# h rows transposed into the accumulator at the start of a tile instead of loaded again at its end

**Profile.** One profiled execution on the slowest core, in us unless ns is written; L12 is line 12 of the kernel. 1 busy time (PEld: TensorE's weight loads), 2 busy tenths in 40 slices (PEclk: granted clock), 3 DMA queues, 4 the chain that ended last, 5 costly groups with the idle time before them and its releaser, 6 DMA issues.

```text
span 4292.7 us, 52597 instructions
## 1 busy us (share of the span) xinstructions
PE 3536.7 (82%) x18525; PEld 2674.0 (62%) x18525; DVE 2722.5 (63%) x5720; ACT 2294.4 (53%) x4226; POOL 1407.1 (33%) x1160
## 2 busy tenths in 40 slices
PE   8999999996878999795888787898978667667666
PEld 6777676765666668563555666676856555555555
DVE  4677345136899766535764798697544957757744
ACT  4232211025675565755555667456665676666665
POOL 0000000002434333434453344233433445546554
PEclk9999899998989999896788889899988576666666
DMA  2110313348999999999999999999999999999997
GB/s 94 50 36 16 108 69 99 106 121 314 377 397 385 385 395 399 420 397 395 360 368 391 383 405 412 378 402 379 419 402 398 411 416 421 421 421 421 421 418 308
DMA packets 285828, 1386.28 MB, mean 323 GB/s; under 512 B 35287, under 2 KB 92311, under 8 KB 145269
## 3 DMA queue, kind: packets, MB, share of 16 engines
q0 software_dynamic: 158720, 1143.02, 65.7%
q1 hardware_dynamic: 126845, 239.90, 15.7%
HBM read 1353.41 MB, written 29.75 MB: 322 GB/s over the span
## 4 chain that ended last, share of the span: by engine, by line
PE 40%; DMA 25%; DVE 12%; ACT 7%; issue 4%; POOL 1%; SPq 1%; ACTq 0%; DVEq 0%; POOLq 0%
DMA p_ring<-in_peer_uv,p_idx 14%; PE psum L1561 9%; PE psum L2254 9%; DMA group<-in_peer_uv,p_idx 5%; PE psum L1640 4%; DVE p_ring L2332 4%; PE psum L1565 4%; DMA t_w<-in_w_merge 2%; PE psum L1606 2%; DMA t_w<-in_w_query 2%; ACT p_ring L2298 2%; PE psum L2116 2%; PE psum L1154 1%; PE psum L2086 1%; DVE group L2332 1%
## 5 line engine op out<-in xcount | busy, mean ns | idle before, releaser
L2235 POOL DMA_INDIRECT p_ring<-in_peer_uv,p_idx x806 | 982.4, 1219 | 1359.5 <-PE psum L2254 1249.1
L2332 DVE CUSTOM_DVE_ANT_0 p_ring<-p_ring,p_xn 128x1024 f32<-128x1024 f32 x806 | 980.7, 1219 | 524.6 <-DMA p_ring<-in_peer_uv,p_idx 510.5
L2254 PE MATMUL psum<-ident,p_ring 128*128 128x128 f32 x5944 | 1007.5, 327 | 350.0 <-ACT p_ring L2298 349.2
L2254 PEld LDWEIGHTS psum<-ident,p_ring 128*128 128x128 f32 x5944 | 843.2, 170 | 546.6 <-ACT p_ring L2298 459.5
L2298 ACT ACTIVATE p_ring<-p_ring,p_act_w 128x1024 f32<-128x1024 f32 x743 | 853.7, 1149 | 24.4
L2292 ACT ACTIVATE p_gl<-p_hid 128x1 f32<-128x1 f32 x1088 | 217.4, 200 | 984.2 <-DVE p_hid L2332 981.5
L2235 POOL DMA_INDIRECT group<-in_peer_uv,p_idx x282 | 354.7, 1258 | 1009.0 <-DVE p_idx L1930 517.0
L2254 PE MATMUL psum<-ident,group 128*128 128x128 f32 x2112 | 375.1, 337 | 157.4 <-ACT group L2298 157.0
L1561 PE MATMUL psum<-group,t_w 128*128 128x384 f32 (+1 forms) x1344 | 450.4, 479 | 30.3 <-DMA t_w<-in_w_merge 30.3
L2332 DVE CUSTOM_DVE_ANT_0 group<-group,p_xn 128x1024 f32<-128x1024 f32 x282 | 343.1, 1219 | 182.8 <-DMA group<-in_peer_uv,p_idx 182.6
L2254 PEld LDWEIGHTS psum<-ident,group 128*128 128x128 f32 x2112 | 310.9, 175 | 228.4 <-ACT group L2298 205.1
(11 more groups left out here) (342 smaller groups left out, 4581.4 us busy)
## 6 DMA issues: line engine op xcount, KB each, us to landing
t_w<-in_w_merge SPq DMA_DIRECT2D x72, 768.0 KB, 8.3
t_w<-in_w_query SPq DMA_DIRECT2D x45, 576.0 KB, 8.4
group<-in_cache_kT SPq DMA_DIRECT2D x64, 256.0 KB, 11.4
group<-in_cache_v SPq DMA_DIRECT2D x64, 256.0 KB
p_ring<-in_peer_uv,p_idx POOLq DMA_INDIRECT x806, 11.9
t_w<-in_w_conv SPq DMA_DIRECT2D x24, 512.0 KB, 7.3
t_w<-in_w_outs SPq DMA_DIRECT2D x24, 512.0 KB, 7.9
t_w<-in_w_fox SPq DMA_DIRECT2D x24, 512.0 KB, 24.6
```

The source lines that it names most:

```text
L2235: pool.indirect_dma_start(row[g], None, io["peer_uv"], bass.IndirectOffsetOnAxis(ap=idx[:, u, c:c + 1], axis=0)).then_inc(row_loaded[g], 16)
L2254: last = pe.matmul(acc[u][:, k * P:(k + 1) * P], row[given[at][0]][:, D + k * P:D + (k + 1) * P], ident[:, :], start=(c == 0 and k % 4 == ...
L2332: dve.tensor_tensor_reduce(out=row[g][:, 0:D], in0=row[g][:, 0:D], in1=xn[:, u, :], scale=1.0, scalar=0.0, op0=ALU.mult, op1=ALU.add, accu ...
```

**Old kernel.**

- time, median of 3 runs: 4293.4 us (4290.27 to 4294.8)
- span of the profiled execution: 4292.7 us
- PE (TensorE matmul) busy: 3536.7 us, 82%
- DVE (VectorE) busy: 2722.5 us, 63%
- ACT (ScalarE) busy: 2294.4 us, 53%
- gathers' queue (q0): 1143.02 MB, 65.7% of the 16 DMA engines' span
- other transfers (q1): 239.90 MB, 15.7%
- chain of waits that ended last: PE 40%, DMA 25%, DVE 12%, ACT 7%

**Computes.**

```python
h = x + merged @ w_out
xb = rmsnorm(h, norm2_g)
# per row: 8 heads x 16 chosen experts = 128 expert ids eidx, with weights w
hid = einsum('td,thkd->thk', xb, u[eidx])
act = gelu(hid) * w
h = h + einsum('thk,thkd->td', act, v[eidx])
y = rmsnorm(h, final_g)
```

**Change tried.** The h rows of tile t are already in `xn[:, u, :]` before VectorE scales them there. `seed_pe` transposes them by 8 matmuls into `acc[u]` at that time, and VectorE's scaling waits for it (`seeded`); the first slot of the tile then adds to what stands in the accumulator. The load of the h rows at the end of tiles 0 to 7 and their identity matmul are gone; the identity matmul for `v_sum` in tiles 0 and 3 stays. The last tile (whose `xn` is not in this order of rows) still loads its 64 h rows, behind tile 7's store, and TensorE puts them ten slots before the tile's end into the other accumulator, `acc[1]`, where its end then takes place; its copy to `yT` is made in two halves, and ScalarE calls a one-column Sqrt on `warm` behind it. The final norm's Square also waits for the tile before to be stored.

```diff
@@ stage_experts
-        h_in = [s[:, KD:2 * KD, :].rearrange("p c n -> p (c n)") if t == 0 else hbuf for t in range(9)]
+        warm = m.sb("p_warm", [P, 1])
+        y_bank = [acc[t % 2] if t < 8 else acc[1] for t in range(9)]
@@ choose_dve
                 if t < 8:
+                    dve.wait_ge(seeded, after(t + 1))
                     ch(dve.scalar_tensor_tensor(xn[:, u, :], xn[:, u, :], stat[:, t, 1:2], gain2[:, :], ALU.mult, ALU.mult))
@@ finish_sp
-            yield base + 1
-            sp.wait_ge(h_stored, after(32 * (3 * (g + 1) + (g == 2))))
-            if t:
-                sp.wait_ge(stored, after(16 * t))
-            else:
-                sp.wait_ge(idx_ok, after(part_of(1, 0) + 1))
-            sp.dma_start(h_in[t][0:n, :], io["h_scratch"][t * P:t * P + n, :]).then_inc(h_loaded, 16)
             yield base + 18
             sp.wait_ge(y_ok, after(t + 1))
 ...
             sp.dma_start(y, hbuf[0:n, :]).then_inc(stored, 16)
+            if t == 7:
+                sp.wait_ge(h_stored, after(32 * 10))
+                sp.wait_ge(stored, after(16 * 8))
+                sp.dma_start(hbuf[0:NS, :], io["h_scratch"][8 * P:8 * P + NS, :]).then_inc(h_loaded, 16)
@@ finish_act
-            act.activation(yT[:, :, :], acc[u].rearrange("p (k n) -> p k n", k=KD), ACT.Copy).then_inc(yT_ok, 1)
+            if t == 8:
+                for hf in range(2):
+                    act.activation(yT[:, 4 * hf:4 * hf + 4, :], acc[u][:, 512 * hf:512 * hf + 512].rearrange("p (k n) -> p k n", k=4), ACT.Copy).then_inc(yT_ok, 1)
+                act.activation(warm[:, :], keep["eps"][:, :], ACT.Sqrt)
+            else:
+                act.activation(yT[:, :, :], acc[u].rearrange("p (k n) -> p k n", k=KD), ACT.Copy).then_inc(yT_ok, 1)
             yield base + 10
             act.wait_ge(acc_ps, after(t + 1))
-            act.activation(hbuf[0:n, :], acc[u][0:n, :], ACT.Square, accum_out=stat_f[0:n, 0:1]).then_inc(fss, 1)
+            act.wait_ge(stored, after(16 * t))
+            act.activation(hbuf[0:n, :], y_bank[t][0:n, :], ACT.Square, accum_out=stat_f[0:n, 0:1]).then_inc(fss, 1)
+        def seed_pe(pe, t, u):
+            yield choose_at(t, 96) if t else START
+            if t >= 2:
+                pe.wait_ge(y_ok, after(t - 1))
+            pe.wait_ge(xnb_loaded[u], 16 * (t // 2 + 1))
+            for k in range(KD):
+                last = pe.matmul(acc[u][:, k * P:(k + 1) * P], xn[:, u, k * P:(k + 1) * P], ident[:, :], start=(k % 4 == 0), stop=False,
+                                 is_transpose=True, skip_group_check=True)
+            last.then_inc(seeded, 1)
         def finish_pe(pe, t, u, n):
-            yield slots_to(t + 1) + 7
-            pe.wait_ge(h_loaded, 16 * (t + 1))
+            base, to = slots_to(t + 1), y_bank[t]
+            if t == 8:
+                yield base - 10
+                pe.wait_ge(h_loaded, 16)
+                pe.wait_ge(y_ok, after(8))
+                for hf in range(2):
+                    pe.matmul(to[0:n, hf * 512:(hf + 1) * 512], ident[0:n, 0:n], hbuf[0:n, hf * 512:(hf + 1) * 512],
+                              start=True, stop=False, skip_group_check=True)
+            yield base + 7
             pe.wait_ge(yT_ok, after(t + 1))
-            for hf in range(2):
-                pe.matmul(acc[u][0:n, hf * 512:(hf + 1) * 512], ident[0:n, 0:n], h_in[t][0:n, hf * 512:(hf + 1) * 512],
-                          start=True, stop=False, skip_group_check=True)
 ...
             for k in range(KD):
+                if t == 8 and k == 4:
+                    pe.wait_ge(yT_ok, after(t + 2))
                 for part in range(P // n):
 ...
@@ tensor
-                                         start=(c == 0 and k % 4 == 0), stop=(c == slots - 1 and k % 4 == 3), is_transpose=True,
+                                         start=(c == 0 and k % 4 == 0 and t == 8), stop=(c == slots - 1 and k % 4 == 3), is_transpose=True,
 ...
+            Pace(seed_pe(pe, 0, 0)).to(0)
             for t, u, n, slots in tiles():
-                if t >= 2:
+                if t == 8:
                     pe.wait_ge(y_ok, after(t - 1))
+                    last_end = Pace(finish_pe(pe, t, u, n))
 ...
-                    for x in ends + trunk:
+                    for x in ends + trunk + ([last_end] if t == 8 else []) + ([seed] if c and t < 7 else []):
                         x.to(at)
+                    if c == 0 and t < 7:
+                        seed = Pace(seed_pe(pe, t + 1, 1 - u))
```

More of the change, by code:

```diff
@@ L968, in stage_experts @@
                 "s_ps max exp ri diag ta_ps tb_ps ta_ok tb_ok pv o_ok new_ok").split())
-        hg_normed = m.sem("f_hg_normed")
+        hg_normed, seeded = m.sem("f_hg_normed"), m.sem("p_seeded")
         block = m.block()
@@ L1959, in finish_sp @@
             base = slots_to(t + 1)
-            g = t // 3
-            yield base + 1
-            sp.wait_ge(h_stored, after(32 * (3 * (g + 1) + (g == 2))))
-            if t:
-                sp.wait_ge(stored, after(16 * t))
-            else:
-                sp.wait_ge(idx_ok, after(part_of(1, 0) + 1))
-            sp.dma_start(h_in[t][0:n, :], io["h_scratch"][t * P:t * P + n, :]).then_inc(h_loaded, 16)
             yield base + 18
@@ L1993, in finish_pe @@
                 for hf in range(2):
-                    pe.matmul(acc[u][0:n, hf * 512:(hf + 1) * 512], ident[:, :], v_sum[t][:, hf * 512:(hf + 1) * 512],
-                              start=False, stop=False, skip_group_check=True)
+                    pe.matmul(to[0:n, hf * 512:(hf + 1) * 512], ident[:, :], v_sum[t][:, hf * 512:(hf + 1) * 512],
+                              start=True, stop=False, skip_group_check=True)
             for k in range(KD):
+                if t == 8 and k == 4:
+                    pe.wait_ge(yT_ok, after(t + 2))
                 for part in range(P // n):
-                    last = pe.matmul(acc[u][0:n, k * P:(k + 1) * P], yT[:, k, part * n:part * n + n], ident[:, :],
-                                     start=False, stop=(k % 4 == 3 and part == P // n - 1), is_transpose=True, skip_group_check=True)
+                    last = pe.matmul(to[0:n, k * P:(k + 1) * P], yT[:, k, part * n:part * n + n], ident[:, :],
+                                     start=(k % 4 == 0 and t < 8 and t not in v_sum), stop=(k % 4 == 3 and part == P // n - 1), is_transpose=True,
+                                     skip_group_check=True)
             last.then_inc(acc_ps, 1)
@@ L2006, in finish_dve @@
             dve.wait_ge(frs, after(t + 1))
-            dve.scalar_tensor_tensor(hbuf[0:n, :], acc[u][0:n, :], stat_f[0:n, 1:2], gain_f[0:n, :], ALU.mult, ALU.mult).then_inc(y_ok, 1)
+            dve.scalar_tensor_tensor(hbuf[0:n, :], y_bank[t][0:n, :], stat_f[0:n, 1:2], gain_f[0:n, :], ALU.mult, ALU.mult).then_inc(y_ok, 1)
         def sample_sp(sp):
@@ L2265, in _ @@
                         add_row(t, u, c - 1, slots)
-                    for x in ends + trunk:
+                    for x in ends + trunk + ([last_end] if t == 8 else []) + ([seed] if c and t < 7 else []):
                         x.to(at)
+                    if c == 0 and t < 7:
+                        seed = Pace(seed_pe(pe, t + 1, 1 - u))
                 add_row(t, u, slots - 1, slots)
-                ends = [Pace(finish_pe(pe, t, u, n))]
+                ends = [last_end if t == 8 else Pace(finish_pe(pe, t, u, n))]
             ends[0].to(slots_to(9) + EXPERTS)
```

**Estimate beforehand.** The prediction took transfers to bound the kernel from about 1500 us on, with nothing overlapping in the tail. It summed 9 us for loads and 5.4 us for the tail, about 14 us, to 4279 us, range 4268 to 4288.

**Outcome.** Change in run time: -0.50%.

| | before | after |
|---|---|---|
| median | 4292.4 us (4 runs, 4290.27 to 4294.8) | 4270.45 us (4 runs, 4263.49 to 4271.79) |
| ratio to before, 95% interval | | 0.9950 [0.9938, 0.9962] |
| measured once more, later | 4290.62 us (19 runs) | 4272.43 us (8 runs), 0.9957 [0.9941, 0.9974] |
| span of the profiled execution | 4292.7 us | 4270.0 us |

The profiled execution after the change took 4271.79 us with its span of 4270.0 us. The two measurements together put the kernel at about 0.9954 of the time before, 20 us.

The account below looks back on a forecast made before the run.

Parts of the forecast that it names:

- From 1500 us on the transfers bound the kernel, and TensorE time saved there is mostly idle time gained: From about 1500 us on, DMA engines are busy throughout at 402 to 421 GB/s; only fewer bytes shorten that part.
- The loads cost 9 us: Ends of tiles 0 to 7: dropping the second h-row loads, 4.19 MB, saves 9 us of 10.0 to 10.4 us DMA time.
- The tail gives 5.4 us: Behind the last gather, where nothing overlaps: earlier identity matmul, halved copy and hidden Sqrt table load together save 5.4 us.
- The sum of the three rows: Tail behind the last gather: identity matmul 3.64 us, copy about 0.5 us earlier, table load 1.28 us; together 5.4 us.
- VectorE's wait for the early transposes costs nothing, as they are due 16 slots ahead: Eight tiles, before VectorE's scaling: added transposes are due some 16 slots ahead, more than TensorE trails; wait priced at zero.
- The last tile's early identity matmul comes after the place for the last gather was freed, so it delays no gather: Last tile: the identity matmul moved ahead of the last slots was claimed to delay no gather.
- The strongest way to a slower time: Late early-tile transposes starve gathers, 3 us in each of seven tiles, about 4300 us; slower by over 0.2%: 0.05.

**Why the prediction was right, and what its sum left out.**

The main cause of the gain is the second load of the h rows that is no longer made. With the eight loads alone put back the kernel took 4282.3 us, 0.9985 of the time before, against 0.9950 and 0.9957 in two measurements without them: 13 of the 20 us, with an uncertainty of about 6. With loads and identity matmuls both put back it took 4282.6 us, 0.9975, 9 of the 20. In the stretches 1500 to 2000 and 3000 to 4000 us the kernel is bound by transfers, at a DMA share of 1.00 to 1.01 and 402 to 421 GB/s both before and after, and in tile 7 a load costs its bytes: 32 slots around one load took 85.34 us without it, 86.63 with it, 87.89 with two. The second cause is the shorter tail behind the last gather, 5 us.

Point by point:

- "From 1500 us on the transfers bound the kernel, and TensorE time saved there is mostly idle time gained": it held as said, "mostly", and not all the way: between 2000 and 3000 us the DMA share was 0.98 and 0.99, at 378 and 395 GB/s, below the 402 that the prediction reckoned with. With the pair of identity matmuls made four times at each tile's end, 57 us of TensorE work, the kernel lost 12 us; the one pair that the change removed is therefore worth about 3 us, an estimate that takes the cost to grow evenly with the matmuls; no run measured it clear of the scatter (one pair put back: 4 us with 7 either way). The prediction had put it at nothing.
- "The loads cost 9 us" (10.0 to 10.4 us of a full DMA system, less something for tile 0): the mechanism held, and the size lies within the uncertainty of both measurements, 13 us for the loads put back alone and 9 for loads and matmuls together. For the load in tile 7, where nothing but the transfers binds, the forecast price of 1.25 to 1.30 us was met: 1.25 to 1.29 us. What a load costs in the tiles up to the sixth, where TensorE, VectorE and the loads of weights share the stretch, was not isolated; traces that run the same code up to the tail differ by up to 8 us there (1638.6, 1639.5 and 1646.5 us for tiles 2 to 5). With all loads made twice the kernel lost 39 us where their bytes are worth 20, but there SyncE stood 112 us between the two loads of a tile and kept other loads back.
- "The tail gives 5.4 us": it held. The tail from the last dot product to the end shrank from 22.8 to 17.4 or 17.5 us in every trace where its transposes took 3.62 us, as they did before, and to 15.4 to 15.8 us where they took 1.94 us, at the full clock. By times, with the old tail put back the kernel lost 5 us (6 either way), and with the new tail alone on the old kernel it gained 5 (4 either way). The sum of the three rows (identity matmul, half a copy, table load) left out only that the clock there can differ from run to run, which is worth 1.7 us.
- "VectorE's wait for the early transposes costs nothing, as they are due 16 slots ahead": it held for the tiles that are due so. VectorE waited for them once, 4.9 us, for tile 0, where it had waited 4.4 us for the same rows to land before:

```profile
who waited for it (us, times):
...
  DVE p_xn L1945: 4.9, 1
```

What the prediction did not price is TensorE's own wait at tile 0. Its transposes stand in its queue ahead of other work, and it was idle for 13.28 us until the rows had landed; before, it was idle for 8.09 us at that place and then went on with the work of the trunk. The kernel before:

```profile
986.84 4.28 PE L1154 MATMUL psum<-group,t_w 128*128 128x384 f32 x8 [8.09 <-ACT t_tmp L1718]
```

The kernel after:

```profile
994.06 1.97 PE L1995 MATMUL psum<-ident,p_xn 128*128 128x128 f32 x8 [13.28 <-DMA p_xn<-h_scratch]
```

Tiles 0 and 1 did not become longer by it (807.8 us before, 805.0 after).

- "The last tile's early identity matmul comes after the place for the last gather was freed, so it delays no gather": the outcome held, the reason did not. The last gather's place is freed by the transposes of the row right behind the identity matmul, and GpSimd waited 1.52 us for them:

```profile
4233.62 1.93 PE L2006 MATMUL psum<-p_h,ident 64*64 64x512 f32 x4
...
4235.48 1.09 PE L2276 MATMUL psum<-ident,group 128*128 128x128 f32 x8
...
4236.84 0.94 POOL L2257 DMA_INDIRECT group<-in_peer_uv,p_idx  x1 [1.52 <-PE psum L2276]
```

No harm shows: that gather starts 17.5 us ahead of its dot product, as before, and the last 18 dot products follow one another at 2.46 to 2.49 us, 2.47 to 2.50 before.

- The strongest way to a slower time, the early transposes late in TensorE's queue, did not come about: VectorE's only wait for the transposes is the one of 4.9 us for tile 0.

As for the sum: 14.4 us were forecast and about 20 measured, with 4 either way. With one part put back at a time the terms are 13 for the loads, 3 for TensorE and 5 for the tail, 21 in all. Taken in another order the kernels divide it otherwise: the new tail alone on the old kernel gains 5 us (0.9988), the early transposes added to it, with loads and matmuls still there, 6 (0.9975), and taking loads and matmuls away the last 9. Each of these steps has 4 to 6 us either way, so the runs do not tell where the 6 us lie that the forecast lacks: in TensorE's time, in dearer loads in the early tiles, or in the transposes' earlier place. In tiles 0 and 1 all traces with early transposes but the one with four times the matmuls are 1.3 to 5.1 us shorter than before, with or without the loads, and the kernel with the new tail alone is 0.3 us shorter.

The traces show one place where load and matmul together cost more than each alone. Tile 5 takes 377.5 to 377.8 us in the three traces in which TensorE's identity matmul waits for the load (the kernel before, the new tail alone, both put back), 372.9 with the loads put back alone, 372.7 with the matmuls alone, and 370.5 and 371.5 in the two of the changed kernel. That is 7 of the 12.5 us by which the stretch of tiles 2 to 5 became shorter; what makes it was not found, single traces of this stretch scatter as said, and the one with both put back is of that kernel's longest execution (4294.68 us).

The Trainium skill (page "ScalarE: Activation LUTs", section "What ACT_TABLE_LOAD costs") gives 1283 ns for a table load and 1380 ns for a drain with every switch. This case's trace agrees with the first, 1.28 us. It shows no drain in the tail: before the change the load began 0.01 us after ScalarE's last instruction ended (4284.22 plus 0.19, load at 4284.42) and Sqrt started 0.02 us after the load's end, so 1.3 us is what moving it could bring.

**What to carry to other kernels.**

In a stretch where each gather waits for the transfers ahead of it, one more load cost its bytes at the rate of the stretch here, so data that already lies on the chip in another form (here the rows ahead of their scaling) is worth a detour over an engine with idle time. A piece of work behind the last transfer is priced from the timeline of the tail, row by row, and there the whole of it counts. To weigh two causes of a few us in a kernel whose single executions scatter by 27, compare short stretches of the traces that nothing else moves; a multiplied cause helps only if the multiplication brings in no wait of its own.

**What the runs showed of the hardware that was not expected.**

The granted clock of TensorE in the last 5 us of the program differs between executions of the same code, in the changed kernel 1.00 (2.4 GHz) in one profiled execution and 0.50 (1.2 GHz) in the other, after the same pattern of work: rows at 2.48 us each, transposed by 8 matmuls. The same 16 transposes took 1.94 us and 3.62 us. The Trainium skill (page "TensorE: Matmul & The Clock Gate", part 1) states that the gate knows only half and full rate and that the point of change varies between runs; the two traces agree on the two levels, 0.50 and 1.00.

Two executions' traces of the same kernel, 4270.0 us both, differed by 1.7 us in tiles 0 and 1 and by 1.9 us in the tail; tiles 6 to 8, which the transfers bind, agreed within 0.2 us (812.5 and 812.4 us). A third trace, of the changed kernel with the old tail, has 813.4 us there.
